# Hybrid-mixer encoder with experts on one core: first loads in parts, the norm factor applied inside the experts, output additions spread out, branch turn moved into a unit

## What was changed

The first weight unit and x are loaded in interleaved parts: x is split by columns instead of rows, and the conversions and turns of the start follow the parts. The last branch is turned in the middle of unit 32 instead of before unit 33, and the turned merged rows are split in two halves with a conversion between. At the experts' entry the rows are gathered without the norm factor. `split_h` rounds each quarter as it comes, the norm factor (`r_parts`) is gathered by two matmuls of 2 columns for each expert into `r_e`, and the activation of the expert multiplies with it. The gates are computed after the first gather, and the warm-up matmuls there are gone. The hand-over of gathered rows is in two halves. The four additions of an expert's rows to x, which stood in a row ahead of `take_turned`, are spread over the second chunk, and the next `pick` is made after them. The core of the diff:

```diff
-WARM_START, WARM_X, WARM_PLACES, WARM_SLOTS, WARM_GATHER, WARM_END = 16, 4, 6, 4, 11, 12
+WARM_START, WARM_X, WARM_PLACES, WARM_SLOTS, WARM_END = 16, 2, 6, 4, 12
...
-    put(33, "branch_turn", 0)
+    put(32, "branch_turn", 0)
...
+        FIRST_PARTS = [(0, 0, 1, 0), (0, 1, 2, 1), (0, 2, 4, None), (1, 0, 2, 2), (1, 2, 4, None)]
...
-            for t in range(NT):
-                sp.dma_start(x[:, t, :], A["x"][0, t * P:(t + 1) * P, :]).then_inc(x_in[t], 16)
-            first = A["w_in"][0][0:512, C_PU:C_PU + 512].rearrange("(k p) n -> p k n", p=P)
-            sp.dma_start(col_view(raw[0], 512)[:, 0:2, :], first[:, 0:2, :]).then_inc(first_half_in, 16)
-            sp.dma_start(col_view(raw[0], 512)[:, 2:4, :], first[:, 2:4, :]).then_inc(raw_full[0], 16)
+            first = [A["w_in"][0][u * 512:(u + 1) * 512, C_PU:C_PU + 512].rearrange("(k p) n -> p k n", p=P)
+                     for u in range(2)]
+            x_rows = A["x"][0].rearrange("(t p) d -> p t d", p=P)
+
+            def part(u, k0, k1, landed):
+                sp.dma_start(col_view(raw[u], 512)[:, k0:k1, :], first[u][:, k0:k1, :]).then_inc(landed, 16)
+
+            def x_half(c):
+                cs = slice(c * 512, (c + 1) * 512)
+                sp.dma_start(x[:, :, cs], x_rows[:, :, cs]).then_inc(x_in[c], 16)
+
+            part(0, 0, 1, part_in[0])
+            x_half(0)
+            part(0, 1, 2, part_in[1])
+            part(0, 2, 4, raw_full[0])
+            x_half(1)
+            part(1, 0, 2, part_in[2])
+            part(1, 2, 4, raw_full[1])
...
+                        if not layer and u == 0:
+                            def between():
+                                pe.wait_ge(x_in[1], 16)
+                                turn_x(0, [(2, [0, 1]), (3, [0, 1])], True)
+                        if not layer and u == 2:
+                            between = lambda: stage("mix_norm", 0, 0)
...
+                            last_turn = (lambda: stage("branch_turn", layer, 0)) if u == 32 else None
+                            cols(u0 + u, r % 2, q, "N", 512, None, last_turn)
...
+                    if job is not None:
+                        pe.wait_ge(gather_lo, job * 2 + half + 1)
...
-                last.then_inc(gathered, 1)
+                    if k % 4 == 3:
+                        last.then_inc(gathered, 1)
+
+            def gather_r():
+
+                for t in range(NT):
+                    last = pe.matmul(PB[1][:, 0:2], pick[:, t, :], r_parts[:, t, :],
+                                     start=t == 0, stop=t == NT - 1)
+                last.then_inc(r_gathered, 1)
...
-            key = ("split_h", 1, 0)
-            pe.wait_ge(dve_step, base[key][2] + STAGE_SHAPES["split_h"][2])
+            pe.wait_ge(h_lo_made, 4)
             gather(0)
-            keep_warm(PB[3], WARM_GATHER)
+            pe.wait_ge(dve_step, base[("moe_r", 1, 0)][2] + 3)
+            gather_r()
...
-                    pe.wait_ge(gather_hi, job + 1)
-                    pe.wait_ge(gather_lo, job + 1)
-                    wide(MOE0, job * NF, 0, src, 1)
+                    wide(MOE0, job * NF, 0, src, 1, None, job)
                     wide(MOE0 + 2, job * NF, 2, src, 1)
                     scatter(job)
                     turn_act(NF + job * NF, 1)
                     ffn_loop(MOE0, job * NF, NF + job * NF, src, 1)
-                    pe.wait_ge(moe_added, job + 1)
+                    pe.wait_ge(moe_added, job * 4 + 4)
                     gather(job + 1)
+                    gather_r()
...
+                if layer:
+                    split_h([2])
+                    turn_x(n, [2, 3])
+                    split_h([3])
+                    square(layer, n, [(3, (1, 1))])
+                    warm_root()
+                    take_root(("moe_norm", layer, 0), n)
+                else:
+                    square(layer, n, [(3, (1, 1))])
+                    warm_root()
+                    turn_x(n, [2, 3])
+                    take_root(("ffn_norm", layer, 0), n)
+
+            def split_h(quarters):
+                for n in quarters:
+                    c, t = divmod(n, 2)
+                    cs = slice(c * 512, (c + 1) * 512)
+                    act_e.wait_ge(gained, n + 1)
+                    act_e.activation(h_hi[:, t, cs], nat[:, t, cs], ACT.Copy).then_inc(h_hi_made, 1)
...
+                    act_e.wait_ge(gathered, job * 2 + b + 1)
+                    act_e.activation(e_hi[:, 4 * b:4 * b + 4, :].rearrange("p k n -> p (k n)"),
+                                     MB[2 + b][:, :], ACT.Copy).then_inc(gather_hi, 1)
...
+            act_e.activation(warm[:, :], zeros_r[:, 0:1].bitcast(F32), ACT.Copy)
+            convert_part(0)
             act_e.wait_ge(gains_T_in, 16)
-            turn_x(0, [0, 1])
-            convert_first()
+            turn_x(0, [0])
+            convert_part(1)
+            turn_x(0, [1])
+            convert_part(2)
             turn_x(0, [2, 3])
-            square(0, 0, [(0, (0, 0)), (1, (0, 1)), (2, (1, 0)), (3, (1, 1))])
+            convert_part(3)
+            convert_part(4)
+            square(0, 0, [(0, (0, 0)), (1, (1, 0))])
+            convert(2, 0)
+            square(0, 0, [(2, (0, 1)), (3, (1, 1))])
...
+                        turn_merged(layer, [0, 1])
+                        convert(u0 + u + AHEAD - 1, 0)
+                        turn_merged(layer, [2, 3])
...
-                    if tiles == NT:
-                        last = v.scalar_tensor_tensor(out=act[:, t, :], in0=PB[2 + t][:, :], scalar=r_all[:, 1, t:t + 1],
-                                                      in1=silu_g[:, t, :], op0=ALU.mult, op1=ALU.mult)
-                    else:
-                        last = v.tensor_tensor(act[:, t, :], silu_g[:, t, :], PB[2 + t][:, :], ALU.mult)
+                    scale = r_all[:, 1, t:t + 1] if tiles == NT else r_e[:, 0:1]
+                    last = v.scalar_tensor_tensor(out=act[:, t, :], in0=PB[2 + t][:, :], scalar=scale,
+                                                  in1=silu_g[:, t, :], op0=ALU.mult, op1=ALU.mult)
...
+            def chunk_points(u0, o, c, tiles, add):
+                for i in range(4, 8):
+                    convert(u0 + i + AHEAD, o)
+                    if add and i in (5, 6):
+                        add(i - 5)
+                take_act(u0 + 7, o, c, tiles)
+                if add:
+                    add(2)
+                convert(u0 + 8 + AHEAD, o)
+                if tiles == NT:
+                    take_turned(c, 0, tiles)
+                convert(u0 + 9 + AHEAD, o)
+                if add:
+                    add(3)
+                dve.wait_ge(unit_used, o * RAW + (u0 + 10))
+                take_turned(c, 1 if tiles == NT else None, tiles)
+
             def ffn_points(u0, turns, c0, tiles, third=None, fifth=None, late=None, end=None):
 
                 ahead = lambda u, o: convert(u + AHEAD, o)
                 for i in range(4):
-                    if i == 2 and third:
-                        third()
                     if i == 3:
                         take_act(u0 + 3, turns, c0, tiles)
                     if i or tiles == NT:
                         ahead(u0 + i, turns)
-                if fifth:
-                    fifth()
                 take_turned(c0, None, tiles)
-                with dve.Fori(1, NF) as j:
-                    o = turns + (j - 1)
-                    c = c0 + j
-                    for i in range(4, 8):
-                        ahead(u0 + i, o)
-                    take_act(u0 + 7, o, c, tiles)
-                    ahead(u0 + 8, o)
-                    if tiles == NT:
-                        take_turned(c, 0, tiles)
-                    ahead(u0 + 9, o)
-                    dve.wait_ge(unit_used, o * RAW + (u0 + 10))
-                    take_turned(c, 1 if tiles == NT else None, tiles)
+                chunk_points(u0, turns, c0 + 1, tiles, fifth)
+                if third:
+                    third()
+                with dve.Fori(2, NF) as j:
...
+                    rest(f(e_lo), MB[2 + b][:, :], f(e_hi)).then_inc(gather_lo, 1)
+                dve.wait_ge(r_gathered, job + 1)
+                v.tensor_reduce(r_e[:, :], PB[1][:, 0:2], axis=AX.X, op=ALU.add).then_inc(r_e_made, 1)
...
-            stage("gates", 1, 0)
+            split_h([3])
+            means(("moe_norm", 1, 0))
             stage("slots", 1, 0)
             pick_next(0)
+            take_r(("moe_norm", 1, 0), 3)
+            link(v.tensor_copy(r_parts[:, :, 0], r_all[:, 3, :]))
+            inc(rest(r_parts[:, :, 1], r_all[:, 3, :], r_parts[:, :, 0]))
             stage("passes", 1, 0)
-            stage("split_h", 1, 0)
+            convert(MOE0 + 1, 0)
+            take_gathered(0)
             convert(MOE0 + AHEAD, 0)
-            take_gathered(0)
+            stage("gates", 1, 0)
```

(133 more changed lines are left out.)

88 lines of the change are left out of this document (40 added, 48 removed).

## The computation

```python
for layer in range(2):
    h = rmsnorm(x, norm_mix_g[layer])
    parts = split_columns(h @ w_in[layer])              # 7172 columns
    merged = sum(sigmoid(gate_b) * (mixer_b(parts) @ w_branch[layer, b]) for b in range(4))
    x = x + merged @ w_out[layer]
    h = rmsnorm(x, norm_ffn_g[layer])
    x = x + (swiglu(h) if layer == 0 else moe(h))       # moe: top 2 of 8 SwiGLU experts
y = rmsnorm(x, final_norm_g)

def rmsnorm(x, g): return x * rsqrt(mean(x * x) + 1e-6) * g
def swiglu(h):     return (silu(h @ w_gate) * (h @ w_up)) @ w_down
def moe(h):
    val, idx = top_k(h @ router, 2); w = softmax(val)
    return sum(gate[:, e] * swiglu_e(h) for e in range(8))
```

## Where the time went without the edit

| | us |
| --- | --- |
| median of 3 runs (1843.38 to 1845.65) | 1845.25 |
| profiled execution, its own time | 1842.81 |
| its span | 1840.7 |
| TensorE matmuls busy | 1797.6 (98%) |
| VectorE busy | 1377.2 (75%) |
| ScalarE busy | 1100.4 (60%) |
| `w_lo` subtraction of one unit, VectorE | 2.270 |
| `w_hi` rounding of one unit, ScalarE | 1.902 |

### Profiler output for the unedited kernel

The page is one execution under the profiler, slowest core; times in us unless marked ns, Lnnn a source line. Parts: engine busy times, 40 slices in busy tenths (PEclk is TensorE's granted clock), DMA queues, the critical chain, the costliest instruction groups (busy, mean ns, idle before and its releaser), DMA issues.

```text
span 1840.7 us, 25188 instructions
## 1 busy us (share of the span) xinstructions
PE 1797.6 (98%) x8756; PEld 1477.8 (80%) x8756; DVE 1377.2 (75%) x1239; ACT 1100.4 (60%) x917; POOL 49.9 (3%) x55
## 2 busy tenths in 40 slices
PE   8999999999999999899999999999999999999997
PEld 8978877888798888688878878878788788788786
DVE  5767855445466688568888888888888888888887
ACT  4564444343345643447767667767667676776675
POOL 2001110000000011200000000000000000000000
PEclk9999999999999999979999999999999999999999
DMA  9543446555444444439989989999999899899992
GB/s 305 182 153 122 161 148 198 174 190 186 163 138 164 157 138 159 150 126 372 353 320 362 347 322 367 338 336 364 324 346 365 323 357 365 317 369 330 335 370 100
DMA packets 207452, 478.44 MB, mean 260 GB/s; under 512 B 7904, under 2 KB 12128, under 8 KB 207280
## 3 DMA queue, kind: packets, MB, share of 16 engines
q1 hardware_dynamic: 206288, 474.10, 72.3%
q0 software_dynamic: 1120, 3.73, 0.7%
HBM read 476.75 MB, written 1.05 MB: 260 GB/s over the span
## 4 chain that ended last, share of the span: by engine, by line
PE 92%; DVE 4%; ACT 2%; issue 2%; DVEq 0%; POOL 0%; ACTq 0%
PE PB L552 21%; PE PB L554 20%; PE PB L553 20%; PE MB L552 7%; PE MB L554 7%; PE MB L553 7%; DVE w_lo L1344 2%; PE MB L721 2%; PE PB L899 1%; DVE x_sb L1844 1%; PE MB L951 1%; PE MB L952 1%; ACT w_hi L1015 1%; PE MB L699 1%; PE PB L575 1%
## 5 line engine op out<-in xcount | busy, mean ns | idle before, releaser
L1344 DVE TENSOR_TENSOR w_lo<-raw,w_hi 128x2048 fp32r<-128x2048 f32 x456 | 1025.6, 2270 | 268.1 <-ACT w_hi L1015 265.5
L1015 ACT ACTIVATE w_hi<-raw 128x2048 fp32r<-128x2048 f32 x456 | 865.9, 1902 | 268.3 <-PE PB L554 225.1
L552 PE MATMUL PB<-w_hi,e_hi 128*128 128x512 f32 x896 | 356.3, 398 | 8.1 <-DVE w_lo L1344 8.1
L553 PE MATMUL PB<-w_lo,e_hi 128*128 128x512 f32 x896 | 353.9, 395 | 0.0
L554 PE MATMUL PB<-w_hi,e_lo 128*128 128x512 f32 x896 | 353.9, 395 | 0.0
L552 PE MATMUL PB<-w_hi,hT_hi 128*128 128x512 f32 (+2 forms) x608 | 232.9, 383 | 1.4 <-issue 1.4
L554 PE MATMUL PB<-w_hi,hT_lo 128*128 128x512 f32 (+2 forms) x608 | 229.8, 378 | 0.0
L553 PE MATMUL PB<-w_lo,hT_hi 128*128 128x512 f32 (+2 forms) x608 | 229.3, 377 | 0.0
L552 PE MATMUL MB<-w_hi,aT_hi 128*128 128x512 f32 x560 | 226.5, 404 | 1.6 <-DVE aT_lo L1348 1.6
L554 PE MATMUL MB<-w_hi,aT_lo 128*128 128x512 f32 x560 | 221.0, 395 | 0.0
L553 PE MATMUL MB<-w_lo,aT_hi 128*128 128x512 f32 x560 | 220.9, 394 | 0.0
(11 more groups left out here) (295 smaller groups left out, 1682.8 us busy)
## 6 DMA issues: line engine op xcount, KB each, us to landing
raw<-in_moe_w_gate SPq DMA_DIRECT2D x112, 1024.0 KB, 7.2
raw<-in_moe_w_up SPq DMA_DIRECT2D x112, 1024.0 KB, 6.6
raw<-in_moe_w_down SPq DMA_DIRECT2D x112, 1024.0 KB, 7.0
raw<-in_w_in SPq DMA_DIRECT2D x51, 1024.0 KB, 5.0
raw<-in_ffn_w_gate SPq DMA_DIRECT2D x14, 1024.0 KB, 5.0
raw<-in_ffn_w_up SPq DMA_DIRECT2D x14, 1024.0 KB, 5.0
raw<-in_ffn_w_down SPq DMA_DIRECT2D x14, 1024.0 KB, 4.9
raw<-in_w_branch SPq DMA_DIRECT2D x8, 1024.0 KB, 4.9
```

The lines of the kernel that those rows point to most:

```text
L552: pe.matmul(out, lhs[0], rhs[0], start=first, stop=False)
L553: pe.matmul(out, lhs[0], rhs[1], start=False, stop=False)
L1015: act_e.activation(w_hi[slot_of(u)][:, 0:n], raw[u % RAW][:, 0:n], ACT.Copy).then_inc(hi_made, 1)
L1344: v.tensor_tensor(w_lo[slot_of(u)][:, 0:n], raw[u % RAW][:, 0:n], w_hi[slot_of(u)][:, 0:n].bitcast(F32), ALU.subtract).then_inc(lo_made, 1)
```

## Timing with the edit

Run time went down by 1.6%.

The changed kernel takes 1816.62 us (median of 4, 1815.82 to 1817.9), the kernel before in the same comparison 1845.45 us. The ratio is 0.9844, 95% interval 0.9827 to 0.9861: 28.8 us less. The two profiled spans differ by 26.2 us; the profiled execution of before took 1842.81 us, 2.6 us under its median.

A forecast was written before the change was run, and what follows sets the result against it. TensorE works 98% of the span, so only gaps, idling behind warm-up matmuls and slow-clock stretches can be won back. Gains of 4.5, 4, 9.5 and 6.5 us sum to 24.5, less 2, from 1845.25: 1823 us, range 1815 to 1834.

The forecast's parts named there:

- Start: Start of the kernel: smaller parts, an early table load and squares behind the conversions win back 4.5 us.
- Last branch: Last branch of both layers: turning its rows half a unit earlier hides TensorE's waits of 4.5 us; 4 us.
- Experts' entry: Entry to the experts: table load, gates, subtractions and most warm-up leave the path, router and choice shorten; 9.5 us.
- the table load: At the experts' entry: a table load of 1.28 us leaves the path.
- router and choice: At the experts' entry: the router and the choice shorten the path by about 1 us.
- the gates: At the experts' entry: about 2.5 us of gates leave the path.
- The warm-up behind the gather: Before the first expert's product: most of 4.06 us of warm-up matmuls leaves the path.
- the first products might then run at half clock: First expert: without the warm-up its first products may run at half clock; no separate size given.
- Experts: Eight experts: additions spread into each unit's slack end late `w_lo` waits of about 1 us; net 6.5 us.
- the factor: In each expert: the gathered factor adds about 0.15 us of TensorE time.
- The 2 us taken off: Whole kernel: 2 us subtracted from the 24.5 us sum for waits that move rather than vanish.
- The feared stall of 2.73 us in each expert: Eight experts: additions all stall on nearly full VectorE, adding 21.8 us, giving 1849 us; chance of slower 0.03.

## Afterwards

### Why the prediction was right on the time and where its steps were off

The forecast was 1823 us in a range of 1815 to 1834; measured were 1816.6 us, 28.8 us less than before by the medians and 26.2 us less by the profiled spans. The sum of the forecast's steps was 24.5 us, of which it took off 2 us. The steps missed by +1.1, +3.3, -0.6 and -1.7 us, which partly cancel, so that the sum came near is in part luck.

**Main cause.** TensorE's matmuls of the weights are unchanged; what went is its waiting around them, with warm-up matmuls and stretches at half clock, in four places. By how much earlier the same products start in the two traces the gains are 5.6 us at the start, 7.3 us at the last branch of the two layers, 8.9 us net at the experts' entry and 4.8 us in the eight experts, less 0.4 us lost in the mixers: 26.2 us. (The profiled execution of before was 2.6 us under its median.) The start alone, put into the kernel before, took about 6 us off (1837.89 against 1843.84), though in its one profiled execution, the slowest, only 2.2 us were left at the end. The branch turn with VectorE's reordering took 8.7 us off (1836.76 against 1845.5; by the interval of its ratio 4.6 to 10 us).

**Start: forecast 4.5 us, measured 5.6.** That smaller parts bring the first product and the second unit forward was right; that alone gave 3.6 us. The term missing was the clock: before, TensorE idled 3.7 us and then ran its first 24 matmuls at a granted clock of 0.50 (1.2 GHz); after, it ran them at 1.00 (2.4 GHz), worth 2 us.

**Last branch: forecast 4 us, measured 7.3. This is the step that failed.** It said that turning the branch's rows half a unit earlier hides a wait of 2.25 us in each layer. That wait did go. But turning earlier by itself made the kernel slower: 1847.58 us against 1843.84, ratio 1.0016 (1.0007 to 1.0026). The wait moved to the next place, where TensorE stood 4.0 us for GpSimd's sums and then ran at half clock, since VectorE kept a weight conversion, itself waiting for ScalarE, in front of four merge multiplications. Only with that conversion behind the multiplications did the pair gain 3.4 us in layer 0 and 4.0 us in layer 1. The reordering was in the diff, as a `convert` moved in between the turned merged rows, and the forecast gave it nothing. 1.5 us of the gain in layer 1 was again clock, which had fallen behind the wait.

**Experts' entry: forecast 9.5 us, measured 8.9 net, with the parts mis-sized.**

- The forecast gave 1.3 us to the table load and about 1 us to router and choice. From the output projection to the router's result alone the change gained 4.9 us, and another 0.8 us in the choice. With the square and the table load put back ahead of the router's input, the span was 3.2 us longer: TensorE waited 2.1 us instead of 0.4, and the router's last matmuls ran at half clock. Whether the longer wait brought the clock down is not shown, as in another run it fell there without it. About 1.3 us of the 4.9 is a conversion that no longer stands ahead of the last addition to x on VectorE; that was read from the two traces and not tried alone. The load took 1.28 us in every trace here; the Trainium skill, page "ScalarE: Activation LUTs", section "What ACT_TABLE_LOAD costs", has about 1283 ns for the load itself, and the traces agree.
- The forecast gave 2.5 us to the gates. Put back, they cost 1.2 us at the end of the run, by one trace. Eight warm-up matmuls in front of the gather, 1.9 us at half clock, are now what releases it, so `pick`, which was ready at 770.4 us, could come 1.9 us later at no cost.
- The warm-up behind the gather is gone and the first product follows 3.6 us sooner (0.5 us after the gather instead of 4.06). The forecast had warned that the first products might then run at half clock: they did, for 5.2 us (granted clock 0.50 from 778 to 782, 0.71 from 782 to 786), and with a `w_lo` 0.7 us late behind the gates the lead over the kernel before fell by 2.6 us. By the traces, gates and `h_lo` together brought the gather 2.3 us closer to the choice, and 3.6 less 2.6 us is the balance behind it. The warm-ups' removal and the earlier `h_lo` were not tried alone, so what each is worth by itself stays open.

**Experts: forecast 6.5 us, measured 4.8.** The forecast's own figures, eight waits of 1 us less 1.2 us for the factor, give 6.8. The late `w_lo` is gone as forecast, 1.0 us in each, and from the same place comes 0.25 us more. Against it stand the two factor matmuls, 0.23 us (forecast 0.15), and 0.34 + 0.12 us in the second chunk, where the spread additions make the activation late, which the forecast left out. With the additions in a row again the kernel took 1820.56 us against 1816.62; by the traces spreading them is worth 4.4 us.

**The 2 us taken off** for waits that move had a ground, the branch turn and the second chunk, but they were inside the measured terms. The feared stall of 2.73 us in each expert did not come: the additions cost 0.46 us.

### What to carry to other kernels

Before moving an operation earlier to hide a wait, follow the engine that serves it to its next item: an in-order engine with a conversion waiting at its head holds back ready work, and the gain turns into a larger wait one step on. Count a wait of TensorE at its own length plus what the clock does behind it; in this kernel that added 2 us to a wait of 3.7 and 1.5 us to one of 2.25, and nothing to a second wait of 2.25. Warm-up matmuls of a fixed number are work on the path as soon as what they bridge gets shorter, so they have to be counted anew after every change around them.

### What the runs showed of the hardware that was not expected

The clock also fell with TensorE busy. In the change TensorE has no idle time between 764.4 us, where a wait of 0.4 us ended, and 778.8 us, only router matmuls of 16 columns, warm-up matmuls, matmuls of 8 columns and the gather. The granted clock was (each line has the stretch in us, its length, busy us of PE, PEld, DVE, ACT and POOL, the granted clock, DMA share and GB/s):

```profile
758.00:764.00 6.00, 5.70 (x36) 4.97 (x36) 3.94 (x6) 4.06 (x7) 3.14 (x2) 1.00 0.52 175
764.00:770.00 6.00, 5.60 (x37) 5.37 (x38) 4.04 (x20) 3.37 (x8) 2.76 (x5) 0.77 0.28 87
770.00:774.00 4.00, 4.00 (x20) 4.00 (x20) 3.71 (x10) 0.00 (x0) 0.00 (x0) 0.50 0.02 4
774.00:778.00 4.00, 4.00 (x21) 4.00 (x20) 0.69 (x1) 0.60 (x1) 0.00 (x0) 0.50 0.66 205
```

It came back only some 5 us into the full-width products of the first expert. The place where it fell differed between runs whose TensorE work was the same up to there: between 766 and 767 us it was 1.00 here and 0.50 in the run with the gates put back. And in the kernel before a wait of 2.25 us was followed by half clock in layer 1 and not in layer 0 of the same execution, so the cost of one such wait varies from place to place.
